# First two weight slabs fetched by column block, and the first column block computed for four token tiles before the second

## The chip, the cores and the metric

The kernel runs on all 8 cores of one Trainium2 chip, with the same program on each core and no exchange between cores: core c gets prompt sequence c (2048 tokens) and 16 of the 128 sample tokens. The metric is the device time in microseconds (us) of the slowest core. TensorE (PE) does matmuls and transposes, VectorE (DVE), ScalarE (ACT) and GpSimd (POOL) elementwise work; SyncE (SP) issues transfers. The transfers issued by SP and those issued by GpSimd go through two queues to the same 16 DMA engines.

## What is computed

One inference step of a decoder with two layers. Layer 0 is a chunked gMLP spatial-gating mixer, layer 1 gated linear attention; each is followed by a SwiGLU feed-forward part, with an RMS norm before and after every part. The change touches only the beginning of layer 0: the first norm, and the `v` half of the input projection with its gelu.

```python
def spatial_gate_mixer(x, w_in, ln_g, ln_b, w_s, b_s, w_out):
    z = jax.nn.gelu(x @ w_in, approximate=False)
    u, v = jnp.split(z, 2, axis=-1)                       # (B, L, 2048) each
    v = layer_norm(v, ln_g, ln_b)
    ...
    mixed = jnp.einsum('gts,bnsgc->bntgc', ws, vp) + bias
    y = (u * mixed) @ w_out

h = rms_norm(x, norm_g[i, 0])                             # x: 2048 tokens x 1024
m, vr = spatial_gate_mixer(h, sg_w_in[j], ...)            # sg_w_in: 1024 x 4096
```

## The kernel before

The five engine programs are written out by hand; each engine works its list strictly in order, and waits on semaphores wherever it needs another engine's or a transfer's result.

**Tiles.** The 2048 tokens are 16 tiles of 128 (t = 0 to 15). The `v` half of `sg_w_in` is 1024 rows by 2048 columns, in four column blocks of 512 (nb = 0 to 3). The contraction over 1024 is eight steps (kc = 0 to 7). So one unit (t, nb) is eight matmuls of 128 x 512 into one PSUM bank; a matmul reads the transposed normed tile `hT[:, kc, t]` and the weights `v_w(nb, kc)`. Six banks (0 to 5) go round for the units, banks 6 and 7 for transposes.

**Weights.** Slabs are fetched from HBM by GpSimd's queue and cast from float32 to bf16 on the way (`bring(i)`). Slab 0 holds rows 0 to 511 (kc 0 to 3) and slab 1 rows 512 to 1023 (kc 4 to 7), both of columns 2048 to 3071, thus of the blocks nb = 0 and 1; slabs 2 and 3 hold nb = 2 and 3. Slabs 0 and 1 are each fetched in two transfers of half the rows and all 1024 columns: first kc 0 and 1 (signal `landed_quarter`), then kc 2 and 3 of the slab (signal `landed_slab`). The first slab is issued as the first thing on GpSimd, the second after the masks and the identity are made.

**A tile's way to TensorE.** `load_x(1, t)` on SP fetches the x tile (512 KB). ScalarE squares and sums it (`sq_in`, line 1072), VectorE adds epsilon (`in1`, line 1440), GpSimd takes the power -1/2 (`pin`, line 2063), VectorE scales the tile to bf16 (`hb1`, line 1476), TensorE transposes it (`n1(t)`, line 390), VectorE multiplies by the gain and evicts to `hT` (`ev(1, t)`, line 1405, signal `v_ev`). Then the units of that tile may run. The result is evicted by ScalarE's gelu (`gelu_v(t, nb)`, line 1094).

**Order at the head.** TensorE first does 48 small warm-up matmuls, and more of them between early steps (`keep_warm`, line 452; they write to bank 4, and nobody reads them). For tiles 0 to 2 a unit is cut into quarters, `v_part(t, kq)` (line 442): two kc steps, for both nb = 0 and nb = 1, as soon as the rows of this quarter have landed. From tile 3 on whole units run, `v_unit(t, nb)` (line 428). VectorE evicts tiles 1 and 2 ahead of the next `in1`, and from tile 3 on does `in1(t + 1)` first and then `ev(t)`, then `hb1(t + 1)`. ScalarE squares tiles 0 to 4 first, then takes the gelus by tile, (0,0), (0,1), (1,0) and so on, with the squares of tiles 5 and later in between.

**Gates of x loads.** SP issues x tiles 0, 1 and 2 at once, tile 3 when the first weight transfer has landed, tile 4 after the second, tile 5 after the third, tile 7 after the fourth. From tile 8 on a load waits until its buffer is free.

## Time and profile before

| | |
|---|---|
| median of 3 runs | 1626.04 us |
| the three runs | 1626.05, 1626.04, 1622.8 us |
| profiled execution, its own time | 1623.62 us |
| its span on the slowest core (core 6) | 1622.0 us |
| spans of the eight cores | 1617.8 to 1622.0 us |
| TensorE busy | 1571.9 us (97% of the span) |
| VectorE, ScalarE, GpSimd busy | 55%, 39%, 26% |
| granted TensorE clock, mean per core | 0.993 to 0.994 |

The span is from the first to the last instruction of one core; the device time also holds the little that lies around it. A row of the timeline has the start, the duration in us, engine, line, operation, what is written and read, how many instructions were merged, and in brackets the idle time ahead and what ended it. A granted clock of 1.00 is 2.4 GHz, 0.50 is 1.2 GHz.

### The profile page before, as it was taken

The page shows a single profiled execution, that of the slowest core. Times are in us where ns is not written, and L with a number is a line of the kernel's source. Part 1 is how long each engine was busy: PE and PEld are TensorE (multiplying, and loading weights), DVE is VectorE, ACT ScalarE, POOL GpSimd, SP SyncE. Part 2 cuts the span into 40 slices and gives each one's busy share as a digit, 9 for nine tenths or more (in the row PEclk, how much of TensorE's full clock was granted, in tenths as well). Part 3 has the DMA queues.
Part 4 walks back from the last instruction along what each step waited for, and adds up shares of the span by engine and source line. Part 5 has one row for each costly group of instructions (what it writes and reads, how often), then busy time and mean ns, then how long its engine had stood idle before and what let it go on. Part 6 is the DMA issues. An engine that isn't in the chain of part 4 may idle for free.

```text
span 1622.0 us, 32094 instructions; the slowest of 8 cores (1617.8 to 1622.0 us)
## 1 busy us (share of the span) xinstructions
PE 1571.9 (97%) x10356; PEld 917.3 (57%) x10356; DVE 891.6 (55%) x1639; ACT 627.4 (39%) x1234; POOL 417.8 (26%) x451
## 2 busy tenths in 40 slices
PE   8999999999899999999999999998998999999998
PEld 5544665545566666544446566665665666664443
DVE  4787654556766665134435666666666666632232
ACT  4433333444244444133335555555432444421111
POOL 2324200111353550211112223324213535310000
PEclk9999999999999999999999999999999999999999
DMA  9884820335242430974395233348244424256222
GB/s 226 153 116 68 129 55 16 133 140 124 36 51 29 53 43 12 164 165 121 113 171 133 89 113 111 108 115 170 75 86 53 53 27 54 27 100 148 104 106 104
DMA packets 114690, 157.93 MB, mean 97 GB/s; under 512 B 7938, under 2 KB 82980, under 8 KB 114532
## 3 DMA queue, kind: packets, MB, share of 16 engines
q0 software_dynamic: 69536, 55.94, 25.7%
q1 hardware_dynamic: 44848, 99.89, 19.6%
q8 instruction: 92, 1.51, 0.4%
q14 instruction: 66, 0.54, 0.1%
q10 hardware_dynamic: 148, 0.05, 0.0%
HBM read 168.09 MB, written 43.71 MB: 131 GB/s over the span
## 4 chain that ended last, share of the span: by engine, by line
PE 89%; DMA 4%; issue 2%; ACT 2%; DVE 2%; POOL 0%; DVEq 0%; ACTq 0%; POOLq 0%; SPq 0%
PE ps L624 26%; PE ps L562 13%; PE ps L568 13%; PE ps L522 7%; PE ps L428 6%; PE ps L804 6%; PE ps L790 3%; PE ps L614 3%; PE ps L618 3%; DMA slotk<-ffn_w 2%; PE ps L390 2%; PE ps L741 2%; PE ps L710 1%; DMA slotk<-sg_w_in 1%; PE ps L528 1%
## 5 line engine op out<-in xcount | busy, mean ns | idle before, releaser
L2063 POOL TENSOR_TENSOR stat<-stat,mhalf 128x1 f32<-128x1 f32 (+1 forms) x170 | 104.4, 620 | 735.9 <-DVE stat L1417 352.5
L624 PE MATMUL ps<-hsum,raw 128*128 128x344 bf16 x1632 | 275.6, 311 | 12.9 <-DVE ps L1405 12.7
L624 PEld LDWEIGHTS ps<-hsum,raw 128*128 128x128 bf16 x1632 | 159.9, 98 | 94.4 <-issue 15.1
L1405 DVE TENSOR_TENSOR gh<-gh,ps 128x344 bf16<-128x344 bf16 x264 | 126.4, 510 | 118.3 <-PE ps L618 58.4
L624 PE MATMUL ps<-hT,wsum 128*128 128x344 bf16 x816 | 153.2, 310 | 0.5 <-DVE hsum L1405 0.4
L1417 DVE TENSOR_SCALAR stat<-stat 128x1 f32<-128x1 f32 x63 | 9.6, 152 | 260.6 <-ACT hb L1058 240.7
L1058 ACT ACTIVATE hb<-ps 128x1024 bf16<-128x1024 f32 x60 | 61.1, 1018 | 210.9 <-PE ps L568 171.9
L522 PE MATMUL ps<-hT,slot 128*128 128x512 bf16 (+2 forms) x640 | 123.2, 338 | 1.0 <-DVE vg L1556 1.0
L562 PE MATMUL ps<-slotk,gh 128*128 128x512 bf16 x550 | 122.8, 379 | 0.0
L568 PE MATMUL ps<-slotk,gh 128*128 128x512 bf16 x550 | 122.8, 379 | 0.0
L804 PE MATMUL ps<-slot,hT 128*128 128x512 bf16 x512 | 118.5, 379 | 2.1 <-ACT Vt L1254 0.8
L428 PE MATMUL ps<-slotk,hT 128*128 128x512 bf16 x464 | 102.8, 379 | 0.1
L624 PEld LDWEIGHTS ps<-hT,wsum 128*128 128x128 bf16 x816 | 74.2, 98 | 49.1 <-issue 18.4
L1405 DVE TENSOR_TENSOR hT<-ps,vecs 128x1024 bf16<-128x1024 bf16 (+2 forms) x76 | 80.0, 1062 | 35.8 <-PE ps L390 35.6
L2020 POOL DMA_DIRECT2D raw<-ffn_w x44 | 39.5, 902 | 229.6 <-PE ps L624 193.7
L562 PEld LDWEIGHTS ps<-slotk,gh 128*128 128x128 bf16 x550 | 53.6, 98 | 64.9 <-issue 0.4
L568 PEld LDWEIGHTS ps<-slotk,gh 128*128 128x128 bf16 x550 | 53.4, 98 | 62.4
L1405 DVE TENSOR_TENSOR ps<-ps,m5s 128x344 f32<-128x344 f32 x102 | 53.5, 525 | 62.7 <-ACT m5s L1158 62.1
L1173 ACT ACTIVATE gh<-ps 128x344 bf16<-128x344 f32 x102 | 46.6, 457 | 94.1 <-DVE dif L1405 94.1
L522 PEld LDWEIGHTS ps<-hT,slot 128*128 128x128 bf16 x640 | 59.1, 98 | 38.3 <-issue 1.4
L614 PE MATMUL ps<-hT,raw 128*128 128x344 bf16 x480 | 79.8, 309 | 0.4 <-issue 0.3
L618 PE MATMUL ps<-hT,raw 128*128 128x344 bf16 x480 | 79.8, 309 | 0.0
(254 smaller groups left out, 2619.8 us busy)
## 6 DMA issues: line engine op xcount, KB each, us to landing
xb<-xr SPq DMA_DIRECT2D x47, 512.0 KB, 3.7
raw<-ffn_w POOLq DMA_DIRECT2D x44, 512.0 KB, 9.8
xr<-xb SPq DMA_DIRECT2D x42, 512.0 KB, 2.8
slotk<-ffn_w POOLq DMA_DIRECT2D x10, 1024.0 KB, 25.3
Sch<-st_in SPq DMA_DIRECT2D x16, 512.0 KB, 5.2
sts<-Sch SPq DMA_DIRECT2D x16, 512.0 KB, 4.2
xb<-xp SPq DMA_DIRECT2D x15, 512.0 KB, 3.5
yp<-xb SPq DMA_DIRECT2D x15, 512.0 KB, 2.7
```

The costliest lines, as they stand in the source:

```text
L428: x = e.matmul(ps(b), hT[:, kc, tcols(t)], v_w(nb, kc), start=kc == 0, stop=kc == 7)
L522: x = e.matmul(ps(b + 1, n), W[:, kc, (cc % 4) * 128:(cc % 4) * 128 + 128], hT[:, kc, c0:c0 + n], start=kc == 0, stop=kc == 7)
L562: x = e.matmul(ps(b), act(k), wts(k)[:, 0:512], start=k == 0, stop=k == nk - 1)
L568: x = e.matmul(ps(b + 1), act(k), wts(k)[:, 512:1024], start=k == 0, stop=k == nk - 1)
L614: x = e.matmul(ps(b, NG), R[:, kc, fs], hT[:, kc, gcols(g)], start=kc == 0, stop=kc == 7)
L618: x = e.matmul(ps(b, NG), R[:, 8 + kc, fs], hT[:, kc, gcols(g)], start=kc == 0, stop=kc == 7)
L624: x = e.matmul(ps(b, NG), w[:, k0 + kc, fs], moving(kc), start=first and kc == 0, stop=kc == 3, skip_group_check=not first)
L790: x = e.matmul(ps(b, 256, off=i * 256), slot(W)[:, kc, h * 128:h * 128 + 128], hT[:, kc, p * 256:p * 256 + 256], start=kc == 0, stop=kc == 7)
L804: x = e.matmul(ps(b), hT[:, kc, tcols(t)], slot(W)[:, kc, :], start=kc == 0, stop=kc == 7)
L1058: e.activation(out=junkw[:, :] if last else hb[t % 2][:, :], in_=ps(b, 1024), func=AF.Square, scale=1.0 / 32, accum_out=st(t, 0)).then_inc ...
L1405: return e.tensor_tensor(out=out, in0=a, in1=b, op=op)
L2063: e.tensor_tensor(out=st(t, b, n), in0=st(t, a, n), in1=mhalf[:, 0:n], op=ALU.pow).then_inc(*p_pow.up(key))
```

## The change

The same four transfers are cut the other way. `bring(0)` now fetches the left 512 columns (nb = 0) of all four kc steps of slab 0, `bring(1)` the left columns of slab 1; both are issued first. `bring(0, True)` and `bring(1, True)` fetch the right columns (nb = 1), issued after the masks and the identity. `v_part(t, nb, i)` now does four kc steps (half i) of one block. TensorE works off nb = 0 for tiles 0 to 3 as the tiles arrive, then nb = 1: the first half of all four tiles, then the second half. One warm-up run of 16 is gone. Units (2, 1) and (3, 1) now take the banks of (0, 0) and (1, 0). ScalarE's gelus follow that order: nb = 0 for tiles 0 to 3, then nb = 1, each followed by a square (tiles 5 to 8). VectorE evicts tile 3 ahead of `in1(4)`. SP's gates follow the order of the transfers: tile 4 waits for the left columns of slab 1, tile 5 for the right columns of slab 0.

```diff
-            def v_part(t, kq):
-
-                if kq % 2 == 0:
-                    e.wait_ge(*landed_quarter[kq // 2].at(kq // 2))
-                else:
-                    e.wait_ge(*landed_slab[kq // 2].at(kq // 2))
-                e.wait_ge(*v_ev.at((1, t)))
-                for nb in range(2):
-                    if kq == 0:
-                        take(e, ("v", nb, t), nxt("v", SING6), [(a_gelu, ("v", nb, t))])
-                    for kc in (2 * kq, 2 * kq + 1):
-                        x = e.matmul(ps(bank["v", nb, t]), hT[:, kc, tcols(t)], v_w(nb, kc), start=kc == 0, stop=kc == 7)
-                    if kq == 3:
-                        x.then_inc(*mm.up(("v", nb, t)))
+            def v_part(t, nb, i):
+
+                e.wait_ge(*(landed_slab[i] if nb else landed_quarter[i]).at(i))
+                if i == 0:
+                    take(e, ("v", nb, t), nxt("v", SING6), [(a_gelu, ("v", nb, t))])
+                    e.wait_ge(*v_ev.at((1, t)))
+                for kc in range(4 * i, 4 * i + 4):
+                    x = e.matmul(ps(bank["v", nb, t]), hT[:, kc, tcols(t)], v_w(nb, kc), start=kc == 0, stop=kc == 7)
+                if i == 1:
+                    x.then_inc(*mm.up(("v", nb, t)))
...
             n1(0)
             keep_warm(40)
-            v_part(0, 0)
+            v_part(0, 0, 0)
             keep_warm(20)
             n1(1)
             keep_warm(16)
-            v_part(0, 1)
-            keep_warm(16)
+            v_part(0, 0, 1)
+            v_part(1, 0, 0)
+            v_part(1, 0, 1)
             n1(2)
-            v_part(1, 0)
-            v_part(1, 1)
-            v_part(2, 0)
-            v_part(2, 1)
-            v_part(0, 2)
-            v_part(1, 2)
-            v_part(2, 2)
+            v_part(2, 0, 0)
+            v_part(2, 0, 1)
             n1(3)
-            v_part(0, 3)
-            v_part(1, 3)
-            v_part(2, 3)
-            n1(4)
-            v_unit(3, 0)
-            v_unit(3, 1)
+            v_part(3, 0, 0)
+            v_part(3, 0, 1)
+            for i in range(2):
+                for t in range(4):
+                    v_part(t, 1, i)
+                if i == 0:
+                    n1(4)
             n1(5)
             for t in range(4, 16):
                 v_unit(t, 0)
...
             for t in range(5):
                 sq_in(1, t, xs0[t % 8][:, :])
-            for t in range(16):
+            for t in range(4):
                 gelu_v(t, 0)
-                if t >= 3 and t + 5 < 16:
+            for t in range(4):
+                gelu_v(t, 1)
+                sq_in(1, t + 5, xs0[(t + 5) % 8][:, :])
+            for t in range(4, 16):
+                gelu_v(t, 0)
+                if t + 5 < 16:
                     sq_in(1, t + 5, xs0[(t + 5) % 8][:, :])
                 gelu_v(t, 1)
-                if t < 3:
-                    sq_in(1, t + 5, xs0[(t + 5) % 8][:, :])
...
             for t in range(1, 16):
-                if t < 3:
+                if t < 4:
                     ev(1, t)
                 if t + 1 < 16:
                     in1(1, t + 1)
-                if t >= 3:
+                if t >= 4:
                     ev(1, t)
                 if t + 1 < 16:
                     hb1(t + 1)
...
-            def bring(i):
+            def bring(i, right=False):
...
                 if i < 2:
-                    e.dma_start(out=dst[:, 0:2, :], in_=src[:, 0:2, :]).then_inc(*landed_quarter[i].up(i, 16))
-                    e.dma_start(out=dst[:, 2:4, :], in_=src[:, 2:4, :]).then_inc(*landed_slab[i].up(i, 16))
+                    sig_, cs = (landed_slab[i], slice(512, 1024)) if right else (landed_quarter[i], slice(0, 512))
+                    e.dma_start(out=dst[:, :, cs], in_=src[:, :, cs]).then_inc(*sig_.up(i, 16))
                     return
...
             bring(0)
+            bring(1)
             e.memset(mhalf[:], -0.5).then_inc(*p_c.up("mhalf"))
...
-            bring(1)
+            bring(0, True)
+            bring(1, True)
             e.wait_ge(*p_c.at("ident"))
...
                 if t == 3:
                     e.wait_ge(*landed_quarter[0].at(0))
                 if t == 4:
+                    e.wait_ge(*landed_quarter[1].at(1))
+                if t == 5:
                     e.wait_ge(*landed_slab[0].at(0))
-                if t == 5:
-                    e.wait_ge(*landed_quarter[1].at(1))
                 if t == 7:
                     e.wait_ge(*landed_slab[1].at(1))
                 load_x(1, t)
```

## Rows read from the trace of the kernel before

**Rows 1.** The page: shares by engine in the chain that ended last

```profile
PE 89%; DMA 4%; issue 2%; ACT 2%; DVE 2%; POOL 0%; DVEq 0%; ACTq 0%; POOLq 0%; SPq 0%
```

**Rows 2.** Stretches of core 6: busy us (x instructions) by engine, granted clock, DMA

```profile
core 6: us, PE busy (x) PEld busy (x) DVE busy (x) ACT busy (x) POOL busy (x), PEclk, DMA share, GB/s
50.00:60.00 10.00, 10.00 (x60) 5.00 (x58) 8.52 (x13) 6.12 (x12) 2.72 (x4) 1.00 0.90 158
```

**Rows 3.** Timeline of core 6, 14 to 42 us

```profile
14.41 1.02 PE L442 MATMUL ps<-slotk,hT 128*128 128x512 bf16 x4 [1.91 <-DMA slotk<-sg_w_in]
...
17.73 1.03 PE L442 MATMUL ps<-slotk,hT 128*128 128x512 bf16 x4
...
19.26 0.75 DVE L1476 TENSOR_SCALAR hb<-xs,stat 128x1024 bf16<-128x1024 f32 x1 [0.87 <-POOL stat L2063]
...
20.16 0.61 PE L390 MATMUL ps<-ident,hb 128*128 128x128 bf16 x8 [0.51 <-DVE hb L1476]
...
20.60 6.21 PE L442 MATMUL ps<-slotk,hT 128*128 128x512 bf16 x28
20.87 1.23 DVE L1405 TENSOR_TENSOR hT<-ps,vecs 128x1024 bf16<-128x1024 bf16 x1 [0.86 <-PE ps L390]
...
23.18 1.06 ACT L1072 ACTIVATE junk<-xs 128x1024 bf16<-128x1024 f32 x1 [9.54 <-DMA xs<-xp]
...
25.45 0.75 DVE L1476 TENSOR_SCALAR hb<-xs,stat 128x1024 bf16<-128x1024 f32 x1 [0.87 <-POOL stat L2063]
...
27.32 2.75 PE L442 MATMUL ps<-slotk,hT 128*128 128x512 bf16 x12
...
28.11 1.06 ACT L1094 ACTIVATE vg<-ps 128x512 bf16<-128x512 f32 x2
...
41.40 0.61 PE L390 MATMUL ps<-ident,hb 128*128 128x128 bf16 x8
```

**Rows 4.** SP's waits on core 6, 0 to 50 us: total, times, longest

```profile
SPq L2322 <- DMA slotk<-sg_w_in: 11.8, 1, 11.8
...
SPq L2324 <- DMA slotk<-sg_w_in: 2.7, 1, 2.7
```

**Rows 5.** Core 6, 5 to 16 us: landing of the one x load issued there

```profile
DMA to landing us min/median/max: 8.8/8.8/8.8
```

**Rows 6.** DMA queues, 14 to 18 us: packets, MB, share of 16 engines

```profile
q0 software_dynamic: 321, 0.62, 109.1%
```

**Rows 7.** DMA queues, 96 to 100 us

```profile
q0 software_dynamic: 645, 0.65, 113.2%
```

**Rows 8.** GpSimd's issues of weights on core 6: ns minimum, median, maximum

```profile
L2012 POOL DMA_DIRECT2D slotk<-sg_w_in x2: 721/724/727, 2.4 to 5.4; - x2
L2014 POOL DMA_DIRECT2D slot<-sg_w_in x4: 881/898/917, 72.2 to 74.9; - x4
```

**Rows 9.** SP's issues on core 6, 75 to 76 us

```profile
75.68 0.79 SPq L2346 DMA_DIRECT2D lbS<-sg_ln_b  x1
```

**Rows 10.** DMA queues, 76 to 78 us

```profile
q0 software_dynamic: 258, 0.26, 108.5%
q1 hardware_dynamic: 2, 0.00, 0.1%
```

**Rows 11.** DMA queues, 18 to 20 us (q0 GpSimd's, q1 SP's)

```profile
q0 software_dynamic: 107, 0.20, 61.1%
q1 hardware_dynamic: 59, 0.24, 36.0%
```

**Rows 12.** DMA queues, 164 to 166 us

```profile
q1 hardware_dynamic: 57, 0.10, 63.2%
q0 software_dynamic: 58, 0.03, 23.1%
```

**Rows 13.** Two stretches of core 6 around a fall of the granted clock

```profile
1120.00:1126.00 6.00, 2.16 (x26) 1.48 (x25) 5.22 (x9) 5.70 (x16) 1.38 (x2) 0.89 1.22 258
1126.00:1132.00 6.00, 6.00 (x18) 2.18 (x17) 3.47 (x9) 1.50 (x4) 2.82 (x5) 0.54 1.21 248
```

**Rows 14.** SP's first wait for weights on core 7

```profile
SPq L2322 <- DMA slotk<-sg_w_in: 10.1, 1, 10.1
```

## Prediction

> **What bounds the kernel now.** I read the chain of work that ended last first: it is almost all TensorE [rows 1]. Then I looked for TensorE's idle time by stretches. From 40 us on it is full [rows 2], and what it waits for later (on VectorE and ScalarE) is itself paced by TensorE's own earlier results. So a microsecond won or lost ahead of 41 us should reach the end nearly whole; nothing later is tied to an absolute time. The edit lies wholly in that head, so I followed its timeline for core 6, the slowest core [rows 3].
>
> In the head TensorE meets two streams of transfers, weights and x tiles. The first weight transfer lands just before 14.41 us and TensorE does tile 0's first part. The second has landed by 17.3 us [rows 4], and the second part starts at 17.73. After it comes a warm-up run and a wait of 0.51 us for `hb(2)`. From 20.16 us TensorE is nearly full, since three tiles times two column blocks give it 28 and then 12 matmuls while x tile 3 is still on its way: that tile was issued after the first weight transfer and took 8.8 us [rows 5], its square starts at 23.18 us after ScalarE had idled 9.54 us. The marker by which I compare is the transposes of tile 7 (`n1(7)`), which start at 41.40 us.
>
> The constants, all from [rows 3]. Runs of 4 and of 28 matmuls span 1.03 and 6.21 us, so each further 512-column matmul takes 5.18/24 = 0.2158 us and the last of a run ends 0.38 us after its start. Eight transposes hold TensorE 0.44 us (20.16 to 20.60). From a transpose start to the start of its eviction 0.71 us (20.16 to 20.87), the eviction itself 1.23. From the start of a square to the end of `hb` 3.02 us (23.18 to 25.45 + 0.75), of which the square is 1.25. From the end of an `hb` to TensorE's next instruction 0.15 us (19.26 + 0.75 to 20.16); I use 0.15 also from an eviction to matmuls. Two gelus take 1.06 us; the next start comes 0.5 us after one begins.
>
> **The change part by part.**
>
> Matmuls, transposes, gelus, bytes: the same number. Each transfer still brings half a megabyte (as bf16), but in runs of half the length, so twice as many packets. Cost per byte: with nothing beside them 321 packets of about 2 KB carry 0.62 MB in 4 us, 155 GB/s [rows 6]; 645 packets of about 1 KB carry 0.65 MB in 4 us, 163 GB/s [rows 7]. So the shorter runs cost no bandwidth. The issue on GpSimd takes 0.72 us for 256 runs and 0.90 for 1024 [rows 8]; 512 runs lie between, at most 0.2 us each. Two of them now stand ahead of the identity, as before, so the warm-up starts up to 0.3 us later; on core 6 the wait for the first transfer covers that (without this cover it would cost the 0.3 us). The other two issues, and the memsets they are moved around, are followed by nothing that is late. SP's order of x loads keeps its four gates in the same places of the transfer sequence.
>
> TensorE's new order, worked off on core 6:
>
> 1. Up to 18.59 us nothing changes: first half of tile 0's first block at 14.41, second at 17.73, four matmuls each, as many as before. 18.59 is 17.73 + 4 x 0.2158.
> 2. The warm-up of 16 is gone; tile 1's eight matmuls run until 20.31. Transposes of tile 2 until 20.75, its eviction 21.02 to 22.25. TensorE now has no other work in its queue: the next entry is `v_part(2, 0, 0)`, which waits for this eviction. Before, eight matmuls of tile 1 lay there. Idle until 22.40: **1.65 us**. Eight matmuls, until 24.12.
> 3. `n1(3)` waits for `hb(3)`. VectorE gets to tile 3 after the eviction that ends at 22.25; then 1.77 us to the end of `hb`, 24.0. That holds if x tile 3 has landed by 21.0; in the trace of before it landed at 23.1, which gives `hb(3)` at 26.20 and a further wait of 2.2 us. This is the largest unknown, taken up below.
> 4. With an early x tile 3: transposes 24.15 to 24.6, eviction 24.86 to 26.09, and again nothing between: idle until 26.24, **1.65 us**. Eight matmuls of tile 3 and sixteen of the right block's first half, until 31.41; `n1(4)` until 31.85; sixteen of the second half, until 35.30. The right-block transfers are the third and fourth. Before, TensorE used the third from 24.05 (after 16 of the 28 matmuls that begin at 20.60) and the fourth from 27.32, so they had landed by then; their use is now at 28.0 and 31.9, and the waits for them cost nothing.
> 5. ScalarE's order now puts the square of tile 5 behind `gelu_v(0, 1)`, which cannot run until tile 0's right block closes: last matmul starts at 32.5, ends 32.9. Square at 33.4, and on VectorE `in1(5)` stands ahead of the eviction of tile 4, which stands ahead of `hb(5)`: the chain ends at 36.6 rather than 36.4. `n1(5)` starts at 36.75, where TensorE was free at 35.30: **1.45 us**.
> 6. `v_unit(4, 0)` until 38.9; `hb(6)` follows the eviction of tile 5 (37.46 to 38.69) and ends at 39.4: idle **0.65 us** until 39.6. Then 0.44 and sixteen matmuls, and `n1(7)` starts at 43.5 instead of 41.40: **+2.1 us**.
>
> Cross-check by idle time: from 18.59 to 41.40 there are 22.8 us, of which 80 matmuls and five sets of transposes are 19.45; so before has 3.35 us of warm-up and waits there, and after has 1.65 + 1.65 + 1.45 + 0.65 = 5.4. The difference is 2.05.
>
> **When x tile 3 lands.** Two parts of its 8.8 us can shrink. After its issue at 14.2 or so (8.8 us ahead of 23.1) no packet of the SP queue moved in 14 to 18 us, while 321 weight packets did, some 20 on each of 16 engines [rows 6]. At 75.68 us an SP load was issued while 1 KB weight packets were in flight; in 76 to 78 us 258 of those ran and two of SP's [rows 9, 10]. So the backlog ahead of a new load is about as many packets, and lasts 2.0 to 2.5 us where the packets are half as long, instead of 3.8. Then the two queues share: 59 SP packets in 18 to 20 us beside 107 [rows 11], and where 0.5 KB weight packets meet SP's about 2 KB ones, 57 beside 58, with 63% of the time to SP and 23% to the weights [rows 12]. Turns go by packets, so shorter weight packets leave x more time: an x packet takes 0.195 us of an engine (36.0% of 16 x 2 us over 59), a 2 KB weight packet 0.183 [rows 11], a 1 KB one 0.112 [rows 7]; x tile 3 is 8 x packets per engine, each beside a weight packet, so about 0.6 us come off 3. With 1.3 to 1.8 us of backlog that is about 2 to 2.5 us: x tile 3 lands at 20.6 to 21.1 instead of 23.1. The bounds are 20.6, which gives no wait in step 3, and 23.1 unchanged, a wait of 2.2 us. I take the early end, as both mechanisms stand in [rows 9 to 12].
>
> The bytes that x gains the weights lose. The third and fourth have slack of about 4 us. The second has nearly none: an x packet that gets in at 16.4 us delays its tail by 0 to 0.5 us, and step 1 shifts with it. I take 0.15. Sum: **2.05 + 0.15 = +2.2 us**.
>
> The profiled execution took 1623.6 us with its 1622.0 span; the sum gives 1625.8 for it. The three timed runs lie at 1622.8, 1626.04 and 1626.05; on their median it would be 1628.2. I forecast 1627.3, between these. What a measurement here can tell from no change is about 0.2%, or 3.25 us, so +2.2 counts as no difference, though a loss.
>
> **Rivals.**
>
> A. *x tile 3 no earlier*: turns are shared by bytes. Then step 3 waits 2.2 us more, +4.2 us, 1630.3, slower. For it: only that the trace shows no case of exactly this meeting. Against: [rows 9 to 12]. It decides from a landing at about 22.1 us on. The Trainium skill, "DMA: Bandwidth & Descriptors", section "Queues, rings and completion order", says that each engine goes round the rings packet by packet, and section "SWDGE vs HWDGE vs iDMA" that a packet is preferably up to 4096 B: by that, two short runs could share a packet and x would gain nothing. The counts of 57 and 58 speak against that [rows 12], if a row's packet is the page's.
>
> B. *The clock falls*. Steps 2 to 4 hold 3.3 us of idle time within 5.5, and with a late x tile 3 it is 5.5 us idle within 7.7. In 1120 to 1126 us, TensorE was busy 2.16 of 6 us, and granted clock was 0.89, then 0.54 for the next 6 (half speed, 1.2 GHz, for most of it) [rows 13]: 6 x 0.46 = 2.8 us lost. With the early tile +5, with the late +7: 1631 to 1633, slower. For it: there too several short gaps with short work between them, not one long one, came ahead of the fall, and here the busy time in steps 2 to 4 is 2.2 of 5.5 us. Against: here the work between is one dense run of eight 512-column matmuls, and the 1.91 us of idle ahead of 14.41 went by with the first matmuls at full pace.
>
> C. *Weights sooner*. SP waited 11.8 us for the first transfer on core 6 [rows 4] and 10.1 on core 7 [rows 14] for the same bytes, so its landing is not fixed by the bytes alone. If shorter packets even out the engines and both first transfers come 2 us sooner, everything from step 1 shifts 2 us and the sum is 0; faster by 0.2% would need 5.4 us and there are not that many.
>
> **How the numbers follow.** Main case 48%, A with the clock held 18%, B 18%, C 12%, other 4%. Over +3.25 us: 0.15 of the main case, 0.8 of A, all of B, 0.38 in all. Faster by 0.2%: half of C's noise and the other, 0.06. Same 0.56. Range: 1624.0 (C against the lower runs) to 1632.5 (B). The main case by itself: 1625.5 to 1629.
>
> **What would show it.** The matmul starts at 14.4 and 17.7 unchanged; TensorE idle on evictions at about 21 and 25 us, on `hb(5)` at 35; x tile 3's landing at 21 rather than 23; third and fourth transfers later by about 1 us and unwaited for; `n1(7)` at 43.5; granted clock 1.00 throughout the head; the rest shifted alone. Wrong would be: an `n1(3)` at 26, a clock below 1.00 around 24 to 30 us, or a first transfer that lands far from 14.2.

## The result and the profile after

The changed kernel takes 1632.96 us (median of 6 runs) against 1624.71 us for the kernel before (6 runs): ratio 1.0052, 95% interval 1.0041 to 1.0063. It is slower by some 8 us, where +2.2 us was forecast with 1632.5 as the upper end. One of the six runs of each kernel fell in a slower state of the chip (1716.0 and 1795.3 us), and the ratios here and below leave such runs out. Run again later (`after_again`, below) the ratio was 1.0064 [1.0047, 1.0081]. The profiled execution took 1633.57 us.

The spans of the cores: first to last instruction, and the mean granted clock.

```profile
core 1: 1631.9 us, clock 0.991
...
core 5: 1627.2 us, clock 0.993
core 6: 1630.9 us, clock 0.992
```

First to be settled is whether the loss lies in the head. From the marker (start of tile 7's transposes) to the end of the span, the mean over the eight cores is 1578.9 us before and 1579.7 after; the marker itself is at 40.8 before and 48.6 after. So 7.8 of the 8.6 us are lost ahead of the marker. TensorE's timeline of core 6 after the change, to be laid beside [rows 3]; L438 is the half blocks (`v_part`), L428 whole units, L448 the warm-up, L390 the transposes, and the last row but one is the marker:

```profile
13.95 0.81 PE L438 MATMUL ps<-slotk,hT 128*128 128x512 bf16 x3 [1.34 <-DMA slotk<-sg_w_in]
14.59 1.28 PE L448 MATMUL ps<-ident 128*128 128x128 bf16 x20
15.71 0.61 PE L390 MATMUL ps<-ident,hb 128*128 128x128 bf16 x8
16.16 1.06 PE L448 MATMUL ps<-ident 128*128 128x128 bf16 x16
19.40 2.75 PE L438 MATMUL ps<-slotk,hT 128*128 128x512 bf16 x11 [2.19 <-DMA slotk<-sg_w_in]
21.99 0.61 PE L390 MATMUL ps<-ident,hb 128*128 128x128 bf16 x8
24.08 1.89 PE L438 MATMUL ps<-slotk,hT 128*128 128x512 bf16 x8 [1.48 <-DVE hT L1401]
28.12 0.61 PE L390 MATMUL ps<-ident,hb 128*128 128x128 bf16 x8 [2.16 <-DVE hb L1472]
30.21 8.19 PE L438 MATMUL ps<-slotk,hT 128*128 128x512 bf16 x23 [1.48 <-DVE hT L1401]
38.24 0.61 PE L390 MATMUL ps<-ident,hb 128*128 128x128 bf16 x8
38.69 3.62 PE L438 MATMUL ps<-slotk,hT 128*128 128x512 bf16 x16
43.68 0.61 PE L390 MATMUL ps<-ident,hb 128*128 128x128 bf16 x8 [1.38 <-DVE hb L1472]
44.42 1.89 PE L428 MATMUL ps<-slotk,hT 128*128 128x512 bf16 x8
46.43 0.61 PE L390 MATMUL ps<-ident,hb 128*128 128x128 bf16 x8
47.30 3.40 PE L428 MATMUL ps<-slotk,hT 128*128 128x512 bf16 x15 [0.26 <-ACT vg L1087]
50.53 0.61 PE L390 MATMUL ps<-ident,hb 128*128 128x128 bf16 x8
50.98 1.24 PE L428 MATMUL ps<-slotk,hT 128*128 128x512 bf16 x5
```

(x11 and x23 are 12 and 24 matmuls of which a record is missing.) On this core the marker moved from 41.40 to 50.53, by 9.1 us. The waits on evictions (1.48 twice) and on the normed tile 5 (1.38) are the forecast's steps 2, 4 and 5. The profile counts idle time from the modelled end of a group of transposes, 0.61 us after its start; the forecast counted from 0.44 us after it, so its numbers for the same waits are 0.17 us larger (1.65, 1.65 and 1.55).

What the forecast did not have are three rows: the second weights at 19.40 instead of 17.73 (1.67 us), the wait for the normed tile 3 (2.16 us, or 2.31 as the forecast counts), and 24 matmuls in 8.19 us, where core 5 takes 5.34 for them (2.85 us):

```profile
29.23 5.34 PE L438 MATMUL ps<-slotk,hT 128*128 128x512 bf16 x24 [1.48 <-DVE hT L1401]
```

These are 6.8 us. The forecast's own steps, counted in its way, come to 2.3 us on this core, and together that is the 9.1.

Why the second transfer is late: SP's waits on core 6 for the first and the second (before: 11.8 and 2.7 [rows 4]).

```profile
SPq L2320 <- DMA slotk<-sg_w_in: 11.1, 1, 11.1
SPq L2322 <- DMA slotk<-sg_w_in: 5.4, 1, 5.4
```

And the weights' queue, 14 to 18 us, beside [rows 6] (a packet is 1 KB as bf16, read as 2 KB of float32; before it was 2 KB and 4 KB):

```profile
q0 software_dynamic: 365, 0.37, 99.3%
```

The engines are nearly as busy as before (99.3% against 109.1%), but carry 0.37 MB instead of 0.62: 92 GB/s in place of 155. This is not the cost per packet of [rows 7], where the same size of packet ran at 163 GB/s. The slowness is not spread evenly, either. The trace has sixteen landing events for each transfer, as many as there are engines; the second transfer's times on core 6 are

```
before      15.3 15.3 15.5 15.6 15.7 15.8 15.8 15.9 16.0 16.0 16.1 16.4 16.7 17.0 17.0 17.3
after       13.5 13.7 13.7 13.7 13.8 13.8 14.2 14.2 14.6 17.2 19.0 19.1 19.1 19.2 19.3 19.3
```

Nine events had come by 14.6 us and the other seven not before 17.2. The wait ends with the last (19.3), so the late ones set the time. Core 0 looks the same (nine by 15.9, seven from 18.3 us on); on core 3 the events are spread from 14.1 to 19.6. The trace does not tell which engine an event belongs to.

The late x tile: its square on core 6 starts at 24.95 us, after 13.61 us of idle ScalarE (23.18 before [rows 3]).

```profile
24.95 1.06 ACT L1065 ACTIVATE junk<-xs 128x1024 bf16<-128x1024 f32 x1 [13.61 <-DMA xs<-xp]
```

And the clock, by stretches of core 6 (columns as in [rows 2]):

```profile
28.00:30.00 2.00, 0.61 (x8) 0.46 (x8) 1.16 (x2) 1.22 (x3) 1.24 (x6) 0.80 0.84 231
30.00:32.00 2.00, 1.79 (x5) 0.71 (x6) 0.88 (x3) 0.00 (x0) 0.61 (x2) 0.50 1.01 354
32.00:34.00 2.00, 2.00 (x6) 0.61 (x5) 0.00 (x0) 0.12 (x1) 0.00 (x0) 0.50 1.03 420
34.00:36.00 2.00, 2.00 (x6) 0.73 (x5) 0.00 (x0) 0.47 (x1) 0.00 (x0) 0.50 1.05 410
```

The granted clock is 0.50 (1.2 GHz) from 29.2 to 36 us; it fell in the last of the waits of 1.48, 2.16 and 1.48 us. Cores 1 and 6 lost 6.8 us of full clock there, core 2 3.4 us; cores 3, 4 and 7 had 3.4 us of it around 15 to 23 us; cores 0 and 5 kept it. All eight had the two waits of 1.48 us. The wait for tile 3 between them was 1.97, 2.25 and 2.16 us on cores 1, 2 and 6, where the clock fell, and 0 to 1.76 us on the five others. In the head before it was 1.00 on all eight.

### The profile page after: what moved, and what is told of

Read it like the earlier page. It is cut to its first block, busy times and chain, and to the rows that moved or that the text cites. A ratio compares the mean times of both kernels' runs of the same rounds, so it can differ in the third digit from the quotient of the medians.

```text
span 1631.9 us, 32052 instructions; the slowest of 8 cores (1625.4 to 1631.9 us)
## 1 busy us (share of the span) xinstructions
PE 1573.2 (96%) x10340; PEld 917.3 (56%) x10340; DVE 892.3 (55%) x1639; ACT 628.1 (38%) x1234; POOL 417.8 (26%) x451
## 3 DMA queue, kind: packets, MB, share of 16 engines
q1 hardware_dynamic: 44848, 99.89, 18.7%
## 4 chain that ended last, share of the span: by engine, by line
PE 87%; DMA 6%; issue 3%; ACT 2%; DVE 2%; POOL 0%; DVEq 0%; ACTq 0%; POOLq 0%; SPq 0%
PE ps L617 25%; PE ps L555 13%; PE ps L561 12%; PE ps L515 7%; PE ps L797 6%; PE ps L428 6%; DMA slotk<-ffn_w 4%; PE ps L783 3%; PE ps L607 2%; PE ps L611 2%; PE ps L390 2%; PE ps L703 1%; PE ps L521 1%; PE ps L815 1%; DMA slotk<-sg_w_in 1%
## 5 line engine op out<-in xcount | busy, mean ns | idle before, releaser
L617 PE MATMUL ps<-hsum,raw 128*128 128x344 bf16 x1632 | 275.5, 311 | 12.9 <-DVE ps L1401 12.7
L617 PEld LDWEIGHTS ps<-hT,wsum 128*128 128x128 bf16 x816 | 74.3, 98 | 48.8 <-issue 18.0
L428 PE MATMUL ps<-slotk,hT 128*128 128x512 bf16 x448 | 99.2, 379 | 0.2
## 6 DMA issues: line engine op xcount, KB each, us to landing
raw<-ffn_w POOLq DMA_DIRECT2D x44, 512.0 KB, 10.2
```

The lines of the kernel that those rows point to most:

```text
L428: x = e.matmul(ps(b), hT[:, kc, tcols(t)], v_w(nb, kc), start=kc == 0, stop=kc == 7)
L617: x = e.matmul(ps(b, NG), w[:, k0 + kc, fs], moving(kc), start=first and kc == 0, stop=kc == 3, skip_group_check=not first)
```

## The experiments

The table has, for every run, the means over the eight cores of the last landing event of the second weight transfer and of x tile 3, of the marker, and the ratio to the kernel before run beside it. `after_pitch` and `after_alias` have one timed execution each (1633.07 and 1638.58 us, where the kernel before beside them had a median of 1625.72), and no ratio. Different groups ran on different chips; those of groups 2 and 3 had landings about 1 us later, so `after_again`, not the first profile, is the yardstick for them. It ran on the chip of group 3; on that of group 2 the nearest to the unaltered change is `after_split`. Of the kernel before there is one profile, taken ahead of all groups.

```
group run             2nd weights  x tile 3  marker  ratio [95%]
      before              17.1       22.5     40.8
      after               19.8       24.9     48.6   1.0052 [1.0041, 1.0063]
1     short_rows          17.9       22.7     41.3   1.0003 [0.9994, 1.0012]
1     cols_only           19.6       24.9     48.0   1.0039 [1.0024, 1.0054]
1     after_warm          20.1       24.8     48.5   1.0085 [1.0065, 1.0105]
1     after_late          17.3       20.6     45.1   1.0030 [1.0017, 1.0044]
2     after_split         21.4       25.3     49.1   1.0042 [1.0027, 1.0057]
2     after_order         21.2       25.6     45.6   1.0035 [1.0021, 1.0049]
2     after_mix           18.2       21.9     43.6   1.0011 [1.0000, 1.0021]
2     after_sq            21.1       25.9     48.5   1.0036 [1.0022, 1.0049]
3     after_again         21.1       25.3     48.8   1.0064 [1.0047, 1.0081]
3     after_pitch         17.5       22.8     46.5
3     after_alias         17.8       24.3     49.5
3     after_x3            22.6       14.1     48.9   1.0060 [1.0039, 1.0080]
4     order_pitch         17.6       23.4     42.8   1.0007 [0.9997, 1.0017]
4     before_nowarm       18.0       22.8     41.6   1.0005 [0.9994, 1.0015]
4     before_late         17.7       22.6     42.2   1.0001 [0.9991, 1.0011]
```

### Is it the shorter runs, or their order?

**short_rows**: the kernel before, each of the four transfers as two, left and right columns.

```diff
-                    e.dma_start(out=dst[:, 0:2, :], in_=src[:, 0:2, :]).then_inc(*landed_quarter[i].up(i, 16))
-                    e.dma_start(out=dst[:, 2:4, :], in_=src[:, 2:4, :]).then_inc(*landed_slab[i].up(i, 16))
+                    for ks, sig_ in ((slice(0, 2), landed_quarter[i]), (slice(2, 4), landed_slab[i])):
+                        for c in range(2):
+                            cs = slice(512 * c, 512 * c + 512)
+                            e.dma_start(out=dst[:, ks, cs], in_=src[:, ks, cs]).then_inc(
+                                *sig_.up(i if c else (i, "a"), 16))
```

> The kernel before, with each of its four transfers cut in two by columns, so that the same rows come in the same order but in runs of half the length (eight issues in place of four). If the length of the runs alone makes some of the 16 engines straggle (first theory), the second signal lands at about 19.3 us instead of 17.3 and x tile 3 at about 24.8 instead of 23.1 on core 6, and the kernel is slower by 2 to 4 us. If it is the column order, or what is queued behind the left columns (rival), the landings stay within 0.7 us of before and the time within 1 us.

No difference in time. The second transfer's mean is 0.9 us later than in the first profile, a little more than the expectation allowed, but runs with whole rows on another chip (`before_nowarm`, `before_late`) have it at 18.0 and 17.7 too. The weights' queue on core 6, 14 to 18 us:

```profile
q0 software_dynamic: 598, 0.58, 111.6%
```

Short runs move 0.58 MB there (145 GB/s), near the 0.62 of [rows 6]. And no x packet moved in these 4 us, as before: 598 packets of 1 KB stood ahead of x tile 3, where 321 of 2 KB did. It landed at 22.7 us on the mean, before at 22.5. From its issue to its first packet it took 3.9 to 4.2 us on the eight cores before, and 3.7 to 4.2 here; to its landing 8.8 and 8.4 us on the mean. So the backlog ahead of the tile did not shrink with the packets, which is what it would do if it counted in packets and not in bytes.

**cols_only**: the kernel before, its four transfers as left and right columns of slab 0, then of slab 1, with TensorE's order kept.

```diff
-                if kq % 2 == 0:
-                    e.wait_ge(*landed_quarter[kq // 2].at(kq // 2))
-                else:
-                    e.wait_ge(*landed_slab[kq // 2].at(kq // 2))
+                e.wait_ge(*landed_quarter[kq // 2].at(kq // 2))
+                e.wait_ge(*landed_slab[kq // 2].at(kq // 2))
...
+                    e.dma_start(out=dst[:, :, 0:512], in_=src[:, :, 0:512]).then_inc(*landed_quarter[i].up(i, 16))
+                    e.dma_start(out=dst[:, :, 512:1024], in_=src[:, :, 512:1024]).then_inc(*landed_slab[i].up(i, 16))
```

> The kernel before with its own order of work on every engine, but each slab fetched as left columns, then right columns (512 runs of 1 KB per transfer); the first two quarters wait for both transfers of slab 0. TensorE's first v matmul then waits for the second transfer, at about 17.5 to 19.5 us instead of 14.4. If column transfers straggle here too, the second lands at 19 or later; by the rival that the left columns of slab 1 being second matters, it lands at 17.3. The order of work being the old one, with few gaps on evictions, I expect the marker n1(7) at 43 to 45 us (41.4 before, 50.5 in the changed kernel) and the time 2 to 4 us over before.

The marker was expected at 43 to 45 us and came at 48.0. The start waits for two transfers by construction, and during that wait the granted clock fell on all eight cores, from 14 to 18 us on and for 6.8 or 10.2 us, so most of its 7 us say nothing of the change. What it adds: here already the first transfer is late (15.9 us on the mean, against 13.6 before and 14.2 in `short_rows` on the same chip), where the right columns of the same rows are queued right behind the left ones.

**after_split**: the changed kernel, each transfer cut in two by rows.

```diff
-                    e.dma_start(out=dst[:, :, cs], in_=src[:, :, cs]).then_inc(*sig_.up(i, 16))
+                    for h in range(2):
+                        ks = slice(2 * h, 2 * h + 2)
+                        e.dma_start(out=dst[:, ks, cs], in_=src[:, ks, cs]).then_inc(*sig_.up(i if h else (i, "a"), 16))
```

> The changed kernel with each of its four weight transfers issued as two of half the rows (256 runs of 1 KB each instead of 512, in the same order of addresses). Theory S (it is the size of one transfer: with 512 runs in one, some of the 16 engines fall behind): the second transfer of weights lands at 16.5 to 17.7 us as before instead of 19.3 to 20.9, x tile 3 at about 22 to 23, tile 7's transposes at 45 to 46 us instead of 48.6, and a time of about 1628 to 1630. Theory C (it is the order: left columns of both slabs together, whatever the cut): the second transfer still lands at 19 to 21 us, tile 7's transposes stay at 48 to 49, and the time at 1632 to 1633. Whole-row transfers of 1 KB runs cut in the same way had the second at 16.3 to 19.8.

Theory S falls: the second transfer is at 21.4. It is the order, not the size of one transfer.

**after_late**: the changed kernel, the right columns issued behind the powers of tiles 1 and 2 (at 12 to 13 and 18 to 19 us) instead of at 5 us.

```diff
-            bring(0, True)
-            bring(1, True)
             for t in range(4):
                 pin(1, t)
+                if t in (1, 2):
+                    bring(t - 1, True)
```

> The changed kernel with the two transfers of right columns issued later, behind the powers of tiles 1 and 2 on GpSimd (about 12 and 18 us in place of 4.8 and 5.6). If the straggling of the second transfer and the long way of x tile 3 come from the right columns queued behind (first theory here), the second transfer lands at 16 to 17 us and x tile 3 at 19 to 21, and the kernel is 3 to 5 us faster than the changed one. If they come from the short runs themselves (rival), the second transfer still lands at 19 us, x tile 3 a little sooner, and the time falls by 0 to 2 us.

The second transfer is back at 17.3: the left columns come in time, though read in the same pieces from the same places, once the right columns are issued 7 to 8 us later. They are slow only with the right columns queued right behind them. Whether that is the number of requests queued or where they lie was tried next.

**after_pitch** and **after_alias**: the changed kernel with other sources. The first reads slabs 0 and 1 from the output projection (rows 4 KB apart in HBM, not 16, and another matrix); the second lets the right-column transfers read the left columns. Both therefore compute with other weights.

```diff
+                    src = wmap["sg_w_out"][li][r0:r0 + 512, 0:1024].rearrange(...)      # after_pitch
...
-                    e.dma_start(out=dst[:, :, cs], in_=src[:, :, cs])...
+                    e.dma_start(out=dst[:, :, cs], in_=src[:, :, 0:512])...                     # after_alias
```

> The changed kernel, but slabs 0 and 1 are read from the output projection (rows 4 KB apart in place of 16 KB), same runs of 2 KB in HBM, same sizes, queue and order; the numbers computed from them are another matrix's. Theory P (where the pieces lie in HBM: 2 KB pieces 16 KB apart, as the left columns are, come slower for part of the engines): the second transfer lands at 16.5 to 18 us in place of 19.3 to 21. Theory Q (the number of short runs queued behind it): it still lands at 19 to 21 us.

> The changed kernel, but the third and fourth transfers read the left columns once more instead of the right ones (the right block is computed with the left block's weights); bytes, runs, destination and queue stay. If the second transfer is late because the third reads the other half of the same rows beside it, it lands at 16.5 to 18 us; if all 2 KB pieces 16 KB apart are slow together, it is as late as in the changed kernel or later, 20 to 22 us, and the third and fourth are later too; if it is the number of runs queued, 19 to 21 us and nothing else changes.

> The changed kernel, unaltered, once more on this chip, as the yardstick of the three runs beside it: the runs of the group before had the second transfer at 20 to 22 us where the first profile of the changed kernel had it at 19.3 to 20.9. Expected: a ratio of about 1.004 to 1.005 as before; if landings differ by a microsecond from chip to chip or from run to run, the second transfer here lands at 20 to 22 us.

Bytes, packets, queue and order of issue are those of `after_again`, and the second transfer lands at 17.5 and 17.8 in place of 21.1. Core 6's queue in 14 to 18 us, in `after_again`:

```profile
q0 software_dynamic: 386, 0.39, 103.7%
```

in `after_pitch`:

```profile
q0 software_dynamic: 613, 0.61, 109.2%
```

and in `after_alias`:

```profile
q0 software_dynamic: 518, 0.52, 111.5%
```

So the place in HBM decides: 2 KB pieces of rows 16 KB apart, with left columns of one slab and right columns of the other read together, run at 97 GB/s for some 4 us; other pieces run at 130 to 153. Left beside right is not enough by itself: `short_rows` reads both halves of the same 256 rows together, 16 KB apart, at 145 GB/s. Which combinations are slow stays open. The Trainium skill, "DMA: Bandwidth & Descriptors", section "Latency and other measured facts", has a row of this kind, for copies with larger row pitches: 207 GB/s at 512 KiB, 103 at 4 MiB, and full rate again with 4 KiB of padding; it infers that streams fall on the same HBM channels. Our trace agrees in kind: pieces of rows 4 KB apart ran at the full rate (153 GB/s), though they are another matrix's, so that pitch is not the only thing that changed. Which channels meet here no run shows.

A warning stands in `after_alias`. Its second transfer is early, but x tile 3 is not (24.3), so TensorE waits longer for it, the clock fell at 26 to 30 us on all eight cores, and the marker (49.5) is no better. On core 6:

```profile
23.17 1.89 PE L438 MATMUL ps<-slotk,hT 128*128 128x512 bf16 x8 [1.48 <-DVE hT L1401]
28.11 1.01 PE L390 MATMUL ps<-ident,hb 128*128 128x128 bf16 x8 [3.05 <-DVE hb L1472]
30.60 7.28 PE L438 MATMUL ps<-slotk,hT 128*128 128x512 bf16 x23 [1.48 <-DVE hT L1401]
```

### What does x tile 3 wait for?

`after_late` tells it, because there the third transfer and the tile are issued at nearly the same time. Core 5, around 13 us:

```profile
12.95 1.21 POOL L2008 DMA_DIRECT2D slotk<-sg_w_in  x1
13.52 0.33 SPq L2299 DMA_DIRECT2D xs<-xp  x1
```

and core 6:

```profile
13.04 1.21 POOL L2008 DMA_DIRECT2D slotk<-sg_w_in  x1
14.34 0.33 SPq L2299 DMA_DIRECT2D xs<-xp  x1
```

On core 5 the tile is issued 0.57 us after the issue of the weights began, and landed at 20.2; on core 6 it was 1.30 us after, and landed at 22.8. All cores fall this way: with a distance of 0.10 to 0.85 us the tile lands at 18.3 to 20.2, with 0.93 to 1.30 at 22.4 to 22.8.

**before_late**: the kernel before, slab 1 issued behind the power of tile 1.

```diff
-            bring(1)
             for t in range(4):
                 pin(1, t)
+                if t == 1:
+                    bring(1)
```

> The kernel before with slab 1 (third and fourth transfers) issued behind the power of tile 1, at about 12 us, so that nothing of it is queued when x tile 3 is issued at 14 us. If the backlog sets the tile's landing, it lands at 18.5 to 20.5 us instead of 21.2 to 23.2. It brings nothing all the same, since TensorE has landed weights to work on until 26 us: tile 7's transposes at 40.5 to 41.5 us, ratio 0.999 to 1.001. If the third transfer then lands after 24 us, TensorE waits for it: 41.5 to 43 us, and up to 1.001.

Six cores have the tile issued 1.66 to 2.11 us after the third transfer's issue began, and it lands at 22.5 to 26.0; cores 3 and 7 have it at 0.55 and 0.03 us, and it lands at 19.5 and 18.7. That is 16 of 16 cores in two kernels. `after_mix` below, with the same late issue, adds eight more: with 0.01 to 1.06 us the tile lands at 19.6 to 20.7, with 1.50 to 2.77 at 22.9 to 24.4. One of its cores had 1.06 us and was early, where 0.93 us was late in `after_late`, so the border lies near 1 us and is not sharp. The tile waits behind the weights that were issued well ahead of it; issued within a microsecond of them it gets in front, and gains about 3 us. The earlier tile is worth nothing in the kernel before (ratio 1.0001): its markers on cores 3 and 7 are 42.6 and 41.0, among those of the others (41.4 to 43.9), as TensorE has landed work until 25 us or later.

**after_x3**: the changed kernel, x tile 3 issued at once behind tile 2.

```diff
                 if t == 3:
-                    e.wait_ge(*landed_quarter[0].at(0))
```

> The changed kernel with x tile 3 issued at once, behind tile 2, instead of behind the first weight transfer. It prices the late x tile. If the only effect is the tile's: it lands by 16 us, TensorE's wait on the normed tile 3 (2.2 us on core 6) goes, the two waits on evictions (1.48 each) stay, the clock falls on fewer cores, and tile 7's transposes start 2 to 2.5 us earlier than in the changed kernel beside it: a time about 2 us shorter. If its half megabyte instead delays the first weights by what it takes of the engines (512 KB at 150 to 170 GB/s is some 3 us), all comes later: first weights at 15 to 17 us, and no gain, or up to 2 us of loss.

The second expectation holds. The tile lands at 14.1, and TensorE's wait for the normed tile is gone, but both weight transfers come later (first 16.7 against 14.5, second 22.6 against 21.1), the marker stays (48.9) and so does the time. Core 6:

```profile
17.20 1.48 PE L438 MATMUL ps<-slotk,hT 128*128 128x512 bf16 x3 [3.85 <-DMA slotk<-sg_w_in]
...
22.85 2.75 PE L438 MATMUL ps<-slotk,hT 128*128 128x512 bf16 x11 [0.73 <-DMA slotk<-sg_w_in]
...
29.25 0.61 PE L390 MATMUL ps<-ident,hb 128*128 128x128 bf16 x8
```

### TensorE's order

**after_order**: the changed transfers, with the right block of tiles 0 to 2 put ahead of tile 3's blocks.

```diff
+            v_part(0, 1, 0)
+            v_part(1, 1, 0)
+            v_part(2, 1, 0)
             n1(3)
-            v_part(3, 0, 0)
-            v_part(3, 0, 1)
-            for i in range(2):
-                for t in range(4):
-                    v_part(t, 1, i)
-                if i == 0:
-                    n1(4)
+            v_part(0, 1, 1)
+            v_part(1, 1, 1)
+            v_part(2, 1, 1)
+            n1(4)
+            v_unit(3, 0)
+            v_unit(3, 1)
```

> The changed kernel's transfers, but TensorE does the right block of tiles 0 to 2 (24 matmuls) around the transposes of tiles 3 and 4, and tile 3's two blocks after them, as the kernel before does; the order of the gelus goes with it. Theory Q (the loss is in the queue order: landed work for the right block stands behind x tile 3, which is late): the idle time ahead of the transposes of tile 3 (2.2 us) is filled with twelve matmuls if the right columns of slab 0 have landed by 24 us, the wait on tile 3's eviction (1.48 us) too, the clock stays up, and tile 7's transposes start at 44 to 45.5 instead of 48.6: about 1628 to 1629.5. Rival W (the weights set the time): the third transfer, as late as the second, isn't there until 25 to 26 us, the wait only changes its name, and tile 7's transposes start at 47.5 to 49: 1631 to 1633.

The marker is at 45.6 on the mean, 3.2 us ahead of `after_again` with the same landings, and 3.5 ahead of `after_split` on its own chip. Core 6:

```profile
26.31 4.47 PE L438 MATMUL ps<-slotk,hT 128*128 128x512 bf16 x20 [1.48 <-DVE hT L1403]
30.62 0.61 PE L390 MATMUL ps<-ident,hb 128*128 128x128 bf16 x8
31.07 2.75 PE L438 MATMUL ps<-slotk,hT 128*128 128x512 bf16 x11
```

The waits ahead of tile 3's transposes (2.16 us) and on its eviction (1.48) are filled with twelve matmuls each, and no core's clock fell after 28 us in the head. The time gained less than the marker, and less than expected: 1.0035 can't be told from the 1.0042 of `after_split`. On four cores the clock fell once more at about 875 us, of which below.

**after_sq**: the changed kernel with the squares of tiles 5 and 6 ahead of the right block's first gelu.

```diff
+            sq_in(1, 5, xs0[5][:, :])
+            sq_in(1, 6, xs0[6][:, :])
             for t in range(4):
                 gelu_v(t, 1)
-                sq_in(1, t + 5, xs0[(t + 5) % 8][:, :])
+                if t < 2:
+                    sq_in(1, t + 7, xs0[(t + 7) % 8][:, :])
```

> The changed kernel with ScalarE's squares of tiles 5 and 6 ahead of the first gelu of the right block. Prices step 5 of the prediction: the wait of TensorE on the normed tile 5 (1.38 us on core 6) goes, the rest stays: tile 7's transposes at 47.0 to 47.5 us on the mean of the cores instead of 48.6, and a time of about 1631.5. If the wait is instead set by the evictions that stand ahead on VectorE, or x tile 5 lands too late, less than 0.5 us comes off: 1632.5 or more.

The wait goes. From tile 3's transposes to those of tile 5 with the clock up it takes 11.2 us (core 3), in `after_again` 12.7 (core 0): 1.5 us, as step 5 priced it (1.45). `after_again`, core 0:

```profile
28.49 0.61 PE L390 MATMUL ps<-ident,hb 128*128 128x128 bf16 x8 [1.02 <-DVE hb L1472]
...
41.20 0.61 PE L390 MATMUL ps<-ident,hb 128*128 128x128 bf16 x8 [1.38 <-DVE hb L1472]
```

`after_sq`, core 3, where the last row shows no idle time ahead:

```profile
28.42 0.61 PE L390 MATMUL ps<-ident,hb 128*128 128x128 bf16 x8 [0.20 <-DVE hb L1475]
...
39.58 0.61 PE L390 MATMUL ps<-ident,hb 128*128 128x128 bf16 x8
```

The marker's mean gained only 0.3 of it (48.5, where 47.0 to 47.5 was expected): the clock fell in the head on all eight cores, on four of them twice. The ratio can't be told from that of `after_split`, run beside it.

**after_mix**: late right-column transfers and the order by tiles together.

> Both repairs together: the right-column transfers issued only behind the powers of tiles 1 and 2 (as in the run that did this alone: second transfer at 16.7 to 18.4 us, third at 22 to 24, fourth at 26 to 28.5), and the right block of tiles 0 to 2 ahead of tile 3's. If the loss is the sum of these two causes (the late second transfer and x tile, and the queue order), tile 7's transposes start at 41 to 42.5 us, as in the kernel before (40.8), and the time is 1624 to 1626: no difference from the kernel before. If the fourth transfer at 26 to 28.5 is late for its new place ahead of tile 3's blocks, 43 to 44.5 us and 1627 to 1629.

Marker 43.6, ratio 1.0011 [1.0000, 1.0021]: most of the loss is undone, but it does not beat the kernel before. The second expectation came true, the fourth transfer being late (29.4).

**order_pitch**: `after_order` with `after_pitch`'s source, to see whether the two causes add up.

> TensorE's order by tiles (right block of tiles 0 to 2 ahead of tile 3's blocks) together with the reads of slabs 0 and 1 from rows 4 KB apart (another matrix's numbers). If the two causes are separate, their savings add: 48.8 - 2.4 - 3.2, so tile 7's transposes at about 43.2 us, and 2.4 us above the kernel before, close to the 2.2 us that the forecast's own sum had; a ratio near 1.001 to 1.002. If they are the same wait seen twice, 45 to 46 us and 1.003.

They do: 48.8 - 2.3 - 3.2 = 43.3 was due, 42.8 came, and 1.0007. The 2.0 us that stay above the kernel before's 40.8 are about the size of the forecast's +2.2, but the two profiles are of different groups and not all waits are the same; in this group `before_nowarm` has the marker at 41.6.

### The clock and the warm-up

**after_warm**: the changed kernel with 112 small matmuls more, in the four waits.

```diff
+            keep_warm(36)
             v_part(0, 0, 1)
...
             n1(2)
+            keep_warm(20)
             v_part(2, 0, 0)
             v_part(2, 0, 1)
+            keep_warm(36)
             n1(3)
+            keep_warm(20)
```

> The changed kernel with four more runs of small matmuls (36, 20, 36 and 20) put where TensorE stood idle: ahead of the second half of tile 0, after the transposes of tile 2, ahead of and after those of tile 3. If the fall of the clock costs 2 to 3 us on most cores (first theory), the granted clock stays at 1.00 through the head, the 24 matmuls after tile 3 take 5.3 us on every core, and the kernel is 1.5 to 3 us faster than the changed one. If the clock is a side effect and the waits alone set the time (rival), no gain, or a loss of up to 1 us from the longer queue.

In the head it does what it should, on seven cores. The 24 matmuls of core 6 are back at 5.34 us:

```profile
31.08 5.34 PE L438 MATMUL ps<-slotk,hT 128*128 128x512 bf16 x24 [0.36 <-DVE hT L1405]
```

Cores 1, 2 and 6, which had lost clock there, have the marker 2.3 us earlier (47.8 on their mean, not 50.1). That prices Rival B in this kernel at about 2.3 us for three cores. The other five lost 1.1 us (48.9 on their mean, not 47.8): the added matmuls take their time even where the wait is shorter, as from tile 2's to tile 3's transposes, 5.8 us on core 3 and 4.1 without them. So the mean of the marker stayed (48.5 and 48.6). The time is the worst of all, 1.0085, as 4 us were lost far behind the head; core 6:

```profile
876.57 0.84 PE L893 MATMUL ps<-hT,slot 128*128 128x32 bf16 x27
879.92 0.30 PE L893 MATMUL ps<-hT,slot 128*128 128x32 bf16 x5 [2.50 <-issue]
```

**before_nowarm**: the kernel before without its second warm-up run of 16.

```diff
             v_part(0, 1)
-            keep_warm(16)
             n1(2)
```

> The kernel before without its second warm-up run of 16 small matmuls. TensorE then waits 0.9 us longer for the normed tile 2, which sets the next start anyway: tile 7's transposes at 40.8 us as before, ratio 0.999 to 1.001. If the run keeps the clock up, some cores show a clock of 0.5 for 3.4 or 6.8 us around 20 us, and the ratio is 1.001 to 1.003.

No measurable cost (1.0005 [0.9994, 1.0015]), and no fall of the clock at 20 us on any core. (On cores 0 and 6 it was down for 3.4 us between 14 and 19 us, ahead of the place of the run.)

## Why the prediction was wrong, step by step

The frame held: the loss is in the head, and behind the marker nothing changed beyond 0.8 us.

**Cost per byte: the failed step.** The forecast said that the shorter runs cost no bandwidth, and took +0.15 us for a later second transfer. The first half is right for short runs as such (`short_rows`). But the transfers were also put in another order, and left and right columns of rows 16 KB apart, read together, took the rate from 155 to 92 GB/s. The second transfer was 2.7 us late on the mean, and the term of 0.15 us measured 1.67 on core 6. [rows 7] could not show this: it is one window of another slab, and was taken as the price of a packet, when what changed was where the pieces lie. "C. Weights sooner" did not come either; the first transfer landed at 13.9, before at 13.6.

**Step 1**, first part at 14.41 and second at 17.73: the first held (13.95 on core 6), the second was 19.40.

**When x tile 3 lands: the second failed step.** Forecast 20.6 to 21.1, measured 24.9 on the mean. The observation behind it was right, an SP load moves nothing while weights issued earlier stand ahead [rows 9, 10]; the conclusion that the backlog is a number of packets, and so half as long with short ones, was not. `short_rows` and `after_pitch` have the short packets without the slow reads, and the tile at 22.7 and 22.8: from issue to landing 8.4 and 8.6 us in place of 8.8, where 2 to 2.5 us were to come off. With the slow reads the same backlog lasts longer. The forecast's argument from turns by packets, beside which it cited the Trainium skill, "DMA: Bandwidth & Descriptors", section "Queues, rings and completion order", bore only on the time after the backlog. Rival A's outcome came in place of the main case, with a tile that was later still; whether its reason (turns by bytes) holds no run tells.

**Steps 2 and 4**, TensorE idle on the evictions of tiles 2 and 3, 1.65 us each: both came, on every core, and in size, as 1.48 in the profile's count is 1.65 in the forecast's.

**Step 3**, no wait for the normed tile 3: 2.16 us on core 6. That is the size of the bound which the forecast gave and did not take, but by chance: tile and TensorE had both become some 1.7 us later. On the other cores the wait was 0 to 2.25.

**Step 5**, 1.45 us on `hb(5)`: 1.38 (1.55 in its count), and `after_sq` takes it away. **Step 6**, 6.75 us from tile 5's transposes to tile 7's (36.75 to 43.5): 6.85 (43.68 to 50.53).

**Rival B**, the clock, had 18%. It came on six of eight cores in some form, and cost 2.85 us on core 6 (8.19 against 5.34). Its price (2.8 us) was right, and its place nearly, 29 to 36 us and not 24 to 30. The argument against it, that dense runs of matmuls between the waits would hold the clock, failed on the three cores whose waits were 1.48, then 1.97 to 2.25, then 1.48 us, while the clock stayed up there on the five where the middle one was shorter. The single wait of 1.91 us ahead of 14.41, which it leaned on, says little even of single waits: in the changed kernel the clock fell on cores 4 and 7 at about 15 us, at the end of one of 2.24 and 2.93 us, while core 0 kept it through one of 2.93 us that ended at 21.02.

**The sum.** Forecast +2.2; on core 6 +9.1: 2.28 by the forecast's own steps, 1.67 late second weights, 2.31 tile 3, 2.85 clock. The last three feed one another: late weights leave waits, and where the waits were longest the clock fell. The forecast did price A and B together, at +7 and up to 1633, but ended its range at 1632.5, and gave a late second transfer no rival of its own; all three happened together. The measured 1632.96 lies only just outside, and that closeness is luck: of the 8 us, 1.7 on core 6 came from a cause that the forecast did not have, and the two others it had put outside its main case. Two slips in its sums: the rivals' times stand on a kernel before of 1626.0 us and the main case on 1625.1, so on one base A and B would have been 0.9 us lower; and its chances of a loss over 3.25 us add to 0.40, not 0.38.

**The view of the order.** The new order has no more work at hand than the old one, which is landed tiles times landed weights either way. It only puts work that waits for x tile 3 ahead of right-block work that does not: 3.2 us by `after_order`, a cost that holds part of the waits and of the clock in the sum above and is not one more term.

## What to carry to other kernels

Cutting a transfer another way changes where its pieces lie in memory and what is read beside it, and this can cost more than the shorter pieces do: look at the last of the sixteen landing events, not at the median. In an in-order queue, put the work whose inputs have landed ahead of work that waits for a transfer. When several rivals spring from one late transfer, let the range take their sum, and the late transfer itself.

## What was not expected

- Of the sixteen landing events of the second transfer on core 6, nine had come by 14.6 us and the other seven not before 17.2 to 19.3, at the same bytes.
- One microsecond in the order of issue, between a load of SP and weights of GpSimd, decided about 3 us of landing time, on 24 cores in three kernels, with one core of the 24 near the border on the other side.
- Far behind the head, at about 875 us, TensorE stops for up to 3.1 us on some cores with no dependency to wait for ("issue"), always at the same instruction of a kernel: behind 27 of a group of 32 matmuls in `after_warm`, behind 11 of the same group in `after` and `after_again`. Taking out 16 matmuls of the head moved it 15 matmuls on (`before_nowarm` against the kernel before). It was 1.4 to 2.8 us on all eight cores in `after_warm`, and 1.0 to 2.5 on five in `after_again`; added matmuls are not needed for it, as `before_nowarm` has 1.1 to 3.0 us on seven cores. Where it was long, the clock mostly fell behind it for 3.4 or 6.8 us. In the first profile of the change it was 1.13 us at most and the clock held, so it is no part of the 8 us.
- The trace shows what ends these stops. In the seventeen profiles there are 66 of about 0.5 us or more at this place, and each ends 1.0 to 1.6 us behind the end of a 16 KB packet in the queue that the profile calls "instruction" (on core 6 of `after_warm` the packet ran from 877.59 to 878.47 us, and TensorE went on at 879.92). So what TensorE waits for there is code. Why that packet comes late on some cores and not on others stays open.
